# Triangular inverse in a gated DeltaNet layer: products of 128x128 cut into two 64x64 products on the diagonal

**Profiler page.** The page is one execution under the profiler, slowest core; times in us unless marked ns, Lnnn a source line. Parts: engine busy times, 40 slices in busy tenths (PEclk is TensorE's granted clock), DMA queues, the critical chain, the costliest instruction groups (busy, mean ns, idle before and its releaser), DMA issues.

```text
span 1626.6 us, 31491 instructions
## 1 busy us (share of the span) xinstructions
PE 1582.1 (97%) x13079; PEld 902.0 (55%) x13079; DVE 766.6 (47%) x1856; ACT 369.3 (23%) x629; POOL 94.8 (6%) x136
## 2 busy tenths in 40 slices
PE   6999999999999989989999999999999999999998
PEld 3887977999998879763333333333333333333343
DVE  3699656545438995462423424324224243242244
ACT  3345524444334354220001010010010100100102
POOL 0111005010012200030000000000000000000100
PEclk8999799999999997989999999999999999999999
DMA  9886028993538770129999999999999999999996
GB/s 383 354 316 250 17 94 352 408 340 141 233 123 317 290 301 1 59 105 407 395 407 404 420 420 409 420 405 420 420 409 420 409 409 420 403 420 420 404 420 258
DMA packets 81511, 528.94 MB, mean 325 GB/s; under 512 B 9088, under 2 KB 9216, under 8 KB 23520
## 3 DMA queue, kind: packets, MB, share of 16 engines
q1 hardware_dynamic: 69728, 481.05, 73.2%
q0 software_dynamic: 10080, 40.47, 6.4%
q10 hardware_dynamic: 1568, 5.51, 1.0%
HBM read 509.82 MB, written 36.04 MB: 336 GB/s over the span
## 4 chain that ended last, share of the span: by engine, by line
PE 80%; DVE 12%; DMA 4%; ACT 2%; issue 1%; SPq 0%; POOL 0%; DVEq 0%; ACTq 0%
PE ps L2461 43%; PE ps L2470 6%; DVE yc L1337 5%; PE ps L1948 5%; PE ps L1950 4%; PE ps L1949 4%; PE ps L2136 4%; PE ps L2487 3%; PE ps L2308 3%; DMA raw<-units 2%; DMA extra<-units 1%; DVE wlo L1244 1%; DVE conv L1357 1%; DVE ctmp L1357 1%; PE ps L2077 1%
## 5 line engine op out<-in xcount | busy, mean ns | idle before, releaser
L2487 PE MATMUL ps<-raw,hT 128*32 128x512 f32 x996 | 432.8, 592 | 0.0
L2487 PE MATMUL ps<-extra,hT 128*32 128x512 f32 x972 | 421.9, 592 | 0.0
L2461 PE MATMUL ps<-extra,ht 128*32 128x512 f32 x2736 | 401.8, 592 | 2.0 <-DMA extra<-units 1.3
L2461 PE MATMUL ps<-raw,ht 128*32 128x512 f32 x2640 | 388.2, 592 | 0.0
L1873 DVE TENSOR_TENSOR ae<-ps,sge 96x512 f32<-96x512 f32 x56 | 38.5, 687 | 514.0 <-PE ps L2461 514.0
L2461 PEld LDWEIGHTS ps<-extra,ht 128*32 128x32 f32 x2736 | 116.4, 110 | 261.6 <-issue 261.4
L2461 PEld LDWEIGHTS ps<-raw,ht 128*32 128x32 f32 x2640 | 111.6, 110 | 251.7 <-issue 251.1
L1834 DVE STREAM_TRANSPOSE hT<-ae 32x128 f32<-32x128 f32 x672 | 202.9, 302 | 18.2 <-DVE ae L1873 0.5
L1210 ACT ACTIVATE sge<-ps 96x512 f32<-96x512 f32 x56 | 33.2, 593 | 708.2 <-PE ps L2461 708.0
L1948 PE MATMUL ps<-h_hi,whi 128*128 128x288 f32 x560 | 168.1, 300 | 0.9 <-DVE h_lo L1321 0.9
L1949 PE MATMUL ps<-h_lo,whi 128*128 128x288 f32 x560 | 165.9, 296 | 0.0
(11 more groups left out here) (371 smaller groups left out, 1713.8 us busy)
## 6 DMA issues: line engine op xcount, KB each, us to landing
raw<-units SPq DMA_DIRECT2D x273, 1024.0 KB, 12.6
extra<-units SPq DMA_DIRECT2D x174, 1024.0 KB, 14.7
slots_in<-const_in POOLq DMA_DIRECT2D x18, 512.0 KB, 31.0
slots_out<-const_in POOLq DMA_DIRECT2D x18, 512.0 KB, 32.3
raw<-units SPq DMA_DIRECT2D x16, 512.0 KB, 8.2
sst<-gdn_in POOLq DMA_DIRECT2D x8, 512.0 KB, 5.4
gdns_out<-sst POOLq DMA_DIRECT2D x8, 512.0 KB, 3.7
qst_out<-qpad POOLq DMA_DIRECT2D x2, 1890.0 KB, 11.2
```

What stands on the lines that cost most here:

```text
L2461: last = mm(ps[rows(t), (G_BANK if kind == "g" else U_BANK) + n % 2, :], ht[n // FC % 2][:, a], weights((kind, n, k // 4), k % 4), start=( ...
L2487: last = mm(ps[GROUPS * GT:P, DOWN_BANK[t][half], :], hidden(n, t, k), weights(("d", n, half), k), start=(c == 0 and first), stop=(n in st ...
```

**Old kernel.**

| | value |
|---|---|
| median of three runs | 1618.47 us |
| the profiled execution, its own time | 1628.42 us |
| its span | 1626.6 us |
| TensorE busy | 1582.1 us (97%) |
| VectorE busy | 766.6 us (47%) |
| ScalarE busy | 369.3 us (23%) |
| mean granted TensorE clock | 0.973 |

**Task.**

```python
a_mat = jnp.where(strict, jnp.einsum("bhnid,bhnjd->bhnij", kb, k) * decay, 0.0)
eye = jnp.eye(c, dtype=q.dtype)
t_inv = lax.linalg.triangular_solve(eye + a_mat, jnp.broadcast_to(eye, a_mat.shape),
                                    left_side=True, lower=True, unit_diagonal=True)
u = jnp.einsum("bhnij,bhnjd->bhnid", t_inv, v * beta[..., None])
w = jnp.einsum("bhnij,bhnjd->bhnid", t_inv, kb * jnp.exp(gc)[..., None])
```

**Modification.** For the two prompt blocks, at levels 2 to 32, each product of 128x128 weights becomes two products of 64x64 weights: partitions and columns 0 to 63 of each head, and 64 to 127. Each moves 32 columns instead of 64. VectorE's update of LT becomes two instructions of 64 partitions and 128 elements instead of one of 128 partitions and 256 elements; only the second signals. The masked copies, the transposes, level 64 and the sample block stay as they are.

```diff
@@ inverse_level (VectorE)
                 if s == P // 2:
                     new, part = heads(blk[b]["LT"], P, P)[0:s, :, s:P], bank_heads(Q_AT[blk_i], P, P)[0:s, :, s:P]
+                elif n == P:
+                    for d in (0, P // 2):
+                        near = lambda t: t[d:d + P // 2].rearrange("p (h c) -> p h c", h=H)[:, :, d:d + P // 2]\
+                            .rearrange("p h (g c) -> p h g c", c=2 * s)[:, :, :, s:2 * s]
+                        new, part = near(blk[b]["LT"][:, :]), near(ps[:, bank, :])
+                        if d == 0:
+                            dve.tensor_tensor(new, new, part, ALU.subtract)
                 else:
@@ level_x (TensorE)
+                    elif n == P:
+                        for d in (slice(0, P // 2), slice(P // 2, P)):
+                            last = mm(half(out[d, h, d]), A[d, h, d], half(LT[d, h, d]), start=True, stop=True)
                     else:
                         last = mm(half(out[:, h]), A[:, h], half(LT[:, h]), start=True, stop=True)
@@ level_y (TensorE)
+                    elif n == P:
+                        for d in (slice(0, P // 2), slice(P // 2, P)):
+                            last = mm(half(out[d, h, d]), L[d, h, d], half(PM[d, h, d]), start=True, stop=True)
                     else:
                         last = mm(half(out[:, h]), L[:, h], half(PM[:, h]), start=True, stop=True)
```

**Forecast.** Gain was expected only where TensorE ends the chain, with VectorE hiding it in levels 2 to 8. Per layer 0.3 minus 2.1, about minus 1.8 us, minus 3.6 over both, taken as 3 us: 1615.5 us, range 1609 to 1622.

**Outcome.** The edit cost 1.2% of the run time.

The changed kernel took 1639.74 us (median of four runs, 1633.54 to 1646.25); the kernel before, beside it, 1621.87 us (four runs). The ratio is 1.0115, with a 95% interval of 1.0067 to 1.0163: slower by about 18 us. The ratios given with an interval are not the quotients of the two medians and can differ from them by some tenths of a per cent. Run ten times more beside other experiments it took 1635.1 us against 1617.29 us, ratio 1.0086 (1.0053 to 1.0119).

A forecast was written before the change was run, and what follows sets the result against it.

The forecast's parts named there:

- the halves overlap and a batch costs about 1.2 us: Prompt blocks' inverse: 32 records in different quarters overlap, so a batch takes about 1.2 us, 0.7 us less.
- in levels 2 to 8 TensorE's gain is hidden behind VectorE: Levels 2 to 8: VectorE is busy 4.93 and 4.65 of 5 us, so TensorE's gain there is hidden.
- level 16's level_y gives 0.7 us: Level 16's second product, 2.19 us, where TensorE ends the chain: should shrink by about 0.7 us.
- level 32's level_x, at a clock of 0.53, 1.4 us: Level 32's first product, 3.41 us, where TensorE ends the chain: should shrink by about 1.4 us.
- level 32's level_y 0.4 us: Level 32's second product: 0.4 us more gain per layer.
- each longer update costs 0.12 to 0.15 us, 0.6 us per layer: VectorE's LT update, 0.42 us, becomes two of about 0.27 us; plus 0.6 us per layer, less 0.3 at level 2.
- the kernel ends slower, near 1623 us, only if the quarters do not overlap: Strongest way to end slower: no overlap, 32 records take 2.1 us or more, plus 20 longer updates; over 1% slower 0.02.

**Why the prediction was wrong.**

The forecast was 3 us faster, in a range of 13 us around it; measured was about 18 us slower. Some words for what follows: a level is one doubling step of the inverse, with a first product (level_x), a second (level_y) and VectorE's update of the matrix LT, which the next level_x waits for. The mixer's stretch runs from the first level_x to the first product of the outputs; low-clock time is the time at half clock in and just behind it.

**The main cause is TensorE's clock.** The quarter products do what they should: 32 records in 1.12 us where 16 whole ones took 1.90 to 1.95 us. But between the levels TensorE waits for VectorE, so much of the time saved became gaps: the waits for LT rose from 0.5 to 8.3 us, and TensorE's busy time in the first 20 us of layer 0's mixer fell from 19.41 to 15.96 us. After that the granted clock went from 1.00 to 0.50, that is from 2.4 to 1.2 GHz, and stayed there from about 176 to 207 us, with short spells before and behind; the kernel before had three short spells, of 7, 10 and 7 us between 178 and 216 us. Around the two mixers the clock is low for 78 us, 48 before. So the column sums of level 16, which the change does not touch, took 2.22 us instead of 1.19, and the 32 records with the samples' states 6.83 us instead of 5.21. The mixer's stretch became 8.3 us longer over both layers instead of shorter. The Trainium skill, TensorE: Matmul & The Clock Gate, section "What's actually happening", says that the throttled state is the default and that activity releases it; the traces here agree, with the clock at 0.50 after the thinned stretch.

Whether the idle time or the smaller products lowered the clock is not settled. With every quarter product done twice TensorE waited only 1.4 us for LT before levels 4 to 32, yet in layer 1 the clock was low for 27.3 us. The low-clock time of both mixers together was 44 us there, near the 48 us of before, and the kernel still took 1636.0 us: the longer batches stood in the chain, and over the whole execution its granted clock was 0.971, against 0.979 before.

The test of the clock as the cause is the reverse: with three whole-array products that compute nothing put into each gap, in the profiled executions the low-clock time fell from 78 to 27 us and the two mixers' stretches from 45.7 and 45.1 to 39.0 and 37.7 us. With the update in one instruction the same filling took the kernel from 1628.5 us (ratio 1.0053, 1.0023 to 1.0082) to 1619.8 us (0.9985, 0.9954 to 1.0016). With the update in two parts it took 5.0 us off the median (1635.1 to 1630.1), with intervals that overlap, and it held the clock in four of ten executions only: these took 1618.7 to 1621.9 us at a granted clock of 0.979 to 0.982, the other six 1630.0 to 1640.3 us at 0.965 to 0.974.

The timed runs say the same of the whole kernel. The kernel before had a median granted clock of 0.981 and the changed one 0.9635. By the line through 46 runs of the kernel before, 1.34 us for every 0.001 of clock, that is an estimated 23 us, more than the 18 us measured. At an equal clock the quarter products do pay: with them alone three runs at 0.970 to 0.973 took 1624.0 to 1626.4 us, nine runs of the kernel before at that clock 1628.8 to 1633.2 us.

**The second cause is VectorE's update.** Alone, with whole products, it made the kernel slower by 0.35% (1.0007 to 1.0062), some 6 us, at the same median clock of 0.979 as the kernel before beside it. The prediction added 0.12 to 0.15 us per update, from instructions' durations, and kept 0.6 us per layer. Measured from one block's update to the next it is 0.28 us, 1.37 against 1.09: the first half's whole duration and a start behind it come on top, and the transpose that follows begins later and overlaps the next update less. Twenty such updates are 5.6 us. That step was mis-sized by a factor of two, and only 1.2 us of it over both layers was counted. No trace shows the loss place by place: the two mixers' stretches were 83.0 us against 82.6 before, with 11 us less of low clock, which may have hidden it. Between the two filled kernels the difference was larger, 10.3 us. Their median clocks, 0.9735 and 0.9805, make an estimated 9 us of it by the same line; why the clock was held in all ten executions of one and in four of the other is open.

Point by point:

- The forecast that the halves overlap and a batch costs about 1.2 us: right, 1.12 us at level 2, and 0.66 us for each block where the two come apart. The Trainium skill, TensorEngine Tiling (Array Packing), section "Key Properties", says that tiles can load weights and multiply in parallel; the trace agrees, with 0.65 us for four records of 64x64 weights in opposite quarters and 0.59 us for two of 128x128 weights, all with 256 columns.
- The forecast that in levels 2 to 8 TensorE's gain is hidden behind VectorE: right as to the chain, but the hidden gain was counted as worth nothing, and the granted clock as unchanged. It was worth less than nothing: with TensorE's work thinned out the clock fell for what came after, low for 78 us around the two mixers instead of 48. This is the step that failed.
- The forecast that level 16's level_y gives 0.7 us, level 32's level_x, at a clock of 0.53, 1.4 us, and level 32's level_y 0.4 us: from its start to the next product level 32's level_x did shrink, from 3.41 to 2.35 us, its level_y from 2.27 to 1.75 us, and level 16's level_y only from 2.05 to 1.76 us, as it now ran at the low clock. These terms took the clock elsewhere as given. Level 32's level_x began 24.9 us after the first level_x instead of 21.9, and from there to the outputs it took 21.0 us instead of 19.4, with the low clock lasting through level 64 and the states' products.
- The forecast that each longer update costs 0.12 to 0.15 us, 0.6 us per layer: too small; 0.28 us from update to update.
- The forecast that the kernel ends slower, near 1623 us, only if the quarters do not overlap: it ended on that side, at 1639.7 us, although they overlap.

What stays open: the first profiled execution lost 7.5 us more behind the second mixer, at a clock of 0.51 from 736 to 750 us; the second did not, so this comes and goes with the execution. The two mixers account for 8.2 us between the profiles of before and of the changed kernel's second one; the medians differ by 17.8 us. The profiled execution of before (1628.42 us) was itself about 10 us over its median, so some 10 us of the difference are in no pair of traces here. That execution had a granted clock of 0.973, and the kernel's median is 0.981, so these 10 us too go with the clock; where in the kernel its shorter executions keep it is not shown.

**What to carry to other kernels.**

Making products cheaper on TensorE helps only where TensorE is what the next step waits for; where it waits for another engine, the saved time is idle time, and the products behind it can lose more than was gained, as here, where the granted clock behind the first 20 us was 0.70 and fell to 0.50. Read the granted clock in the stretches behind the change's place too, compare each run's time with its granted clock, and try a kernel with idle whole-array products in the gaps as a cheap test of this cause. Where two engines alternate, price a split instruction from start to start over the whole loop of dependent instructions, not by its duration.

**What the runs showed that was not expected.**

More work made the kernel faster: 27 products per mixer without use took the kernel with quarter products and whole updates from 1628.5 to 1619.8 us, which is no faster than the kernel before (ratio 0.9985, 0.9954 to 1.0016). Doing the quarter products themselves twice did not (1636.0 us): layer 0's low-clock time fell to 17.0 us, yet layer 1's stayed at 27.3 us, and the longer batches stood in the chain. The kernel before runs its two mixers with 23.8 us of low clock each, so it was not at full speed either: both filled kernels had 13.5 or 13.6 us in each in their profiled executions.
